# A larger ring for the expert weights, with rows picked on TensorE and turned on VectorE

### What is the reference?

```python
D_MODEL, SEQ, N_EXPERTS, TOP_K, D_FF_EXPERT = 1024, 256, 8, 2, 3584
def moe_swiglu(h, w_router, w1, w3, w2):
    t = h.reshape(b * s, d)
    top_val, top_idx = lax.top_k(jnp.dot(t, w_router).astype(jnp.float32), TOP_K)
    top_w = jax.nn.softmax(top_val, axis=-1)
    gates = jnp.einsum('tk,tke->te', top_w, jax.nn.one_hot(top_idx, N_EXPERTS, dtype=jnp.float32))
    def expert(args):
        e_w1, e_w3, e_w2, g = args          # 1024x3584, 1024x3584, 3584x1024
        hid = jax.nn.silu(t @ e_w1) * (t @ e_w3)
        return (hid @ e_w2) * g[:, None]
    y = jnp.sum(lax.map(expert, (w1, w3, w2, gates.T)), axis=0)
    ...
```

### What was edited?

The ring takes 168 KB per partition in place of 128. The order of the two column ranges is swapped: the 16 units of 768 KB come first, then 16 of 1024 KB, and w2 is now 14 units of 1024 KB. Four of the 6 KB units share a run of three 8 KB places; nine more places hold 8 KB units, so that 25 units are resident (21 places of 8 KB). To make room, constants are moved, the routing's temporary tiles are overlaid, `act_f` goes, and the area for software DMA descriptors is set to 1 KB. A partition now takes rows of a weight matrix that lie in another order (`(p c)` for `(c p)`), so that the input and the hidden values can be turned in 32x32 blocks by VectorE. The indirect gather and the store of token rows to HBM go: TensorE picks the next visit's rows from SBUF by a matmul with the selection matrix, and VectorE turns them.

```diff
-PASSES = [(0, 512), (4 * 512, 384)]
-RING = 16
+PASSES = [(0, 384), (4 * 384, 512)]
...
+        triples = [(ring_top, 2), (ring_h, 0), (raw, 0), (ring_w, 0)]
+        singles = [ring_low[:, 0, :], ring_low[:, 1, :], ring_h[:, 3, :], ring_top[:, 0, :], ring_top[:, 1, :],
+                   ring_w[:, 3, :], ring_w[:, 4, :], ring_w[:, 5, :], ring_mid[:, 0, :]]
+        FULL = NARROW_UNITS + len(singles)
...
+        PLACE_FREED_BY = (25, 26, 27, 27, 28, 29, 30, 30, 31, 32, 33, 33, 34, 35, 36, 36, 37, 38, 39, 40, 41, 42, 43, 44, 45,
+                          1, 2, 3, 5, 6, 7, 9, 10, 11, 13, 14, 15, 16, 17, 18, 19, 20, 21, 22, 23, 24)
+        def used_before(n):
+            return PLACE_FREED_BY[n] - (NV if n < FULL else 0)
...
             def load_expert_unit(n, e):
...
-                    src = src.rearrange("a (c p) n -> p (a c) n", p=P) if len(src.shape) == 3 else src.rearrange("(c p) n -> p c n", p=P)
+                src = src.rearrange("a (p c) n -> p (a c) n" if len(src.shape) == 3 else "(p c) n -> p c n", c=rows_each)
+                src = src[:, begin:begin + chunks, :]
...
                 if n == at["o1"]:
                     wait_used(sp, last_unit["ff"])
-                    for m in (0, 1):
+                    for m in (0, 1, NARROW_UNITS, NARROW_UNITS + 1):
                         load_expert_unit(m, 0)
...
-            for m in range(3, 7):
+            for m in (4, 5, 6, 7, NARROW_UNITS + 2):
                 load_expert_unit(m, 0)
-            for m in range(7, 10):
-                sp.wait_ge(lo_ready, splits_before(NS - 9 + m))
+            sp.wait_ge(*reached("m", "mixed", HEADS))
+            load_expert_unit(NARROW_UNITS + 4, 0)
+            sp.wait_ge(lo_ready, splits_before(NS))
+            for m in range(8, 12):
                 load_expert_unit(m, 0)
             sp.wait_ge(product, len(group_engine))
-            for m in range(10, RING):
+            for m in (12, 13, 14, 15, NARROW_UNITS + 3, NARROW_UNITS + 5, NARROW_UNITS + 6, NARROW_UNITS + 7):
                 load_expert_unit(m, 0)
-            for n in range(RING, NV):
-                sp.wait_ge(x_used, n - RING + 1)
+            sp.wait_ge(sem("routed"), 1)
+            load_expert_unit(FULL - 1, 0)
+            for n in range(FULL, NV):
+                sp.wait_ge(x_used, used_before(n) + 1)
                 load_expert_unit(n, 0)
...
 # VectorE, in a visit
-                        ins = nc.vector.tensor_tensor(act_f[:, t, 0:width], act_s[:, t, 0:width], bank[3 + t][:, 0:width], ALU.mult)
+                        ins = nc.vector.tensor_tensor(act_s[:, t, 0:width], act_s[:, t, 0:width], bank[3 + t][:, 0:width], ALU.mult)
                     ins.then_inc(sem("act_f_ready"), 1)
+                    dve.wait_ge(sem("act_f_ready"), v * 2 + p + 1)
+                    for t in range(groups):
+                        out = hidden_place(p, t).rearrange("p (k s) -> p k s", s=TILE)
+                        ins = nc.vector.transpose(out, block_columns(p, t))
+                    ins.then_inc(sem("act_t_ready"), 1)
...
+                    dve.wait_ge(sem("rows_picked"), v + 1)
+                    for t in range(following):
+                        ins = nc.vector.transpose(*turned_rows(t))
+                    ins.then_inc(sem("xe_ready"), 1)
...
 # GpSimd
-            for t in range(TT):
-                pool.dma_start(token_rows[t * P:(t + 1) * P, :], xs[:, TT + t, :]).then_inc(sem("token_rows_stored"), 16)
-                pool.indirect_dma_start(slot_row[0:rows, :], None, token_rows, bass.IndirectOffsetOnAxis(ap=slot_token[0:rows, 0:1], axis=0))\
-                    .then_inc(sem("slot_row_landed"), 16)
...
 # TensorE
+            def rows_of(t):
+                for tok in range(TT):
+                    for b in range(4):
+                        ins = nc.tensor.matmul(bank[t][b * TILE:(b + 1) * TILE, 0:TOK], pick[:, tok, t * TILE:(t + 1) * TILE],
+                                               token_h[:, tok, b * TOK:(b + 1) * TOK], start=tok == 0, stop=tok == TT - 1)
+                return ins
...
-                            ins = nc.tensor.transpose(bank[3 + t][:, k * P:(k + 1) * P], act_f[:, t, hidden_columns(p, k)], eye)
...
-    nc = bacc.Bacc("TRN2", target_bir_lowering=False, num_devices=1)
+    nc = bacc.Bacc("TRN2", target_bir_lowering=False, num_devices=1, dynamic_dma_scratch_size=1024)
```

More of the change, by code:

```diff
@@ L322, in build @@
         xs = sb("xs", [P, 2 * TT, D])
-        ident = sb("ident", [P, K_END])
+        with ExitStack() as ring_place:
+            ring_low = sb("ring_low", [P, 2, UW], F32, ring_place)
+        sb("ring_low_below_future", [P, 2 * UW - 2 * P])
         future = sb("future", [P, 2 * P], F32R)
-        near, strict = ident[:, K_NEAR:K_STRICT], ident[:, K_STRICT:K_NEGS]
-        negstrict = ident[:, K_NEGS:K_END]
-        eye = ident[:, 0:P]
         vec_t = sb("vec_t", [P, NVEC])
-        ones = sb("ones", [P, TOK])
         mix_gain = sb("mix_gain", [P, CH])
@@ L333, in build @@
         minus_half = sb("minus_half", [P, 8])
+        route = sb("route", [P, R_END])
+        spread = route[:, 0:4]
+        with ExitStack() as ring_place:
+            sb("kept_of_ident", [P, K_NEAR], F32, ring_place)
+            ring_mid = sb("ring_mid", [P, 1, UW], F32, ring_place)
+        ident = sb("ident", [P, K_END])
+        near, strict = ident[:, K_NEAR:K_STRICT], ident[:, K_STRICT:K_END]
+        negstrict = ident[:, K_NEGS:K_NEAR]
+        eye = ident[:, 0:P]
+        router_w = sb("router_w", [P, CH, EXP])
+        ones = sb("ones", [P, TOK])
         diag = sb("diag", [P, 2 * TT, P])
@@ L417, in build @@
         act_t = sb("act_t", [P, WIDE * FE // 4])
+        pick = sb("pick", [P, TT, SLOTS])
+        current = sb("current", [P, 6])
+        visits = sb("visits", [P, VISITS + 1, 6])
+        ids = sb("ids", [P, 16], I32)
+        with ExitStack() as routing_place:
+            logit = sb("logit", [P, TT, EXP], F32, routing_place)
+            best = sb("best", [P, TT, EXP], F32, routing_place)
+            best_i = sb("best_i", [P, TT, EXP], U32, routing_place)
+            best_f = sb("best_f", [P, TT, 2], F32, routing_place)
+            gates = sb("gates", [P, TT, 4], F32, routing_place)
+            hot = sb("hot", [P, TT, 2, EXP], F32, routing_place)
+            facts = sb("facts", [P, 6, EXP], F32, routing_place)
+            hot_gate = sb("hot_gate", [P, TT, EXP], F32, routing_place)
+            minus_one = sb("minus_one", [P, 8], F32, routing_place)
+            amount = sb("amount", [P, EXP], F32, routing_place)
+            rank = sb("rank", [P, EXP], F32, routing_place)
+            rank_tmp = sb("rank_tmp", [P, EXP, EXP], F32, routing_place)
+            key = sb("key", [P, EXP], F32, routing_place)
+            over_from = sb("over_from", [P, OVERS, EXP], F32, routing_place)
+            over = sb("over", [P, OVERS, EXP], F32, routing_place)
+            over_upto = sb("over_upto", [P, OVERS, EXP], F32, routing_place)
+            over_at = sb("over_at", [P, OVERS, EXP], F32, routing_place)
+            base_hot = sb("base_hot", [P, EXP, EXP], F32, routing_place)
+            base_tmp = sb("base_tmp", [P, EXP, 6, EXP], F32, routing_place)
+            over_hot = sb("over_hot", [P, MAXOVER, OVERS * EXP], F32, routing_place)
+            over_of = sb("over_of", [P, MAXOVER, EXP], F32, routing_place)
+            over_base = sb("over_base", [P, MAXOVER], F32, routing_place)
+            over_tmp = sb("over_tmp", [P, MAXOVER, OVERS * EXP], F32, routing_place)
+            ids_f = sb("ids_f", [P, 16], F32, routing_place)
@@ L429, in build @@
[L429 to L440, removed]
@@ L452, in build, with turned_rows @@
-        narrow_number = ident[:, K_NEGS:K_NEGS + SLOTS]
[L453 to L461, removed]
+        token_h = xs[:, TT:2 * TT, :]
+        narrow_number = ident[:, K_NEGS:K_NEGS + SLOTS]
+        ring_top = sb("ring_top", [P, 5, UW])
+        def turned_rows(t):
+            return (xe[:, :, t * TILE:(t + 1) * TILE],
+                    bank[t][:, 0:TOK].rearrange("p (i c) -> p c i", c=CH))
@@ L482, in build @@
         for p, (first, width) in enumerate(PASSES):
-            chunks = 4 * width // P
-            each = [2] * CH if p == 0 else [2, 1] * (CH // 2)
-            for j in range(CH):
+            for j in range(width // (2 * TILE)):
                 visit_units.append((2, p, j))
-                hidden_rows.append((first // P + sum(each[:j]), each[j]))
+                hidden_rows.append((first // P + 2 * j, 2))
         NV = len(visit_units)
+        NARROW_UNITS = 2 * CH
+        triples = [(ring_top, 2), (ring_h, 0), (raw, 0), (ring_w, 0)]
@@ new lines, in build, with ring_place_of @@
+        singles = [ring_low[:, 0, :], ring_low[:, 1, :], ring_h[:, 3, :], ring_top[:, 0, :], ring_top[:, 1, :],
+                   ring_w[:, 3, :], ring_w[:, 4, :], ring_w[:, 5, :], ring_mid[:, 0, :]]
+        FULL = NARROW_UNITS + len(singles)
+        def ring_place_of(n):
```

(165 more changed lines are left out.)

67 lines of the change are left out of this document (15 added, 52 removed).

### What does the profiler show before the change?

One profiled execution on the slowest core, in us unless ns is written; L12 is line 12 of the kernel. 1 busy time (PEld: TensorE's weight loads), 2 busy tenths in 40 slices (PEclk: granted clock), 3 DMA queues, 4 the chain that ended last, 5 costly groups with the idle time before them and its releaser, 6 DMA issues.

```text
span 1835.9 us, 38812 instructions
## 1 busy us (share of the span) xinstructions
PE 1731.9 (94%) x16965; PEld 1094.0 (60%) x16965; DVE 665.9 (36%) x1169; ACT 546.7 (30%) x967; POOL 64.0 (3%) x64
## 2 busy tenths in 40 slices
PE   6999999999989899999989999999999989998886
PEld 3776677886678678888865453535435343543323
DVE  3664855236776766666663001010000100000001
ACT  3435835335555645454442000000000000000001
POOL 0120000101100000000001000000000000000000
PEclk9999999999999999999999999999999999999999
DMA  8463045654345546556449999999999999999995
GB/s 333 138 219 102 3 148 177 158 149 96 55 138 142 160 135 207 184 183 211 161 172 348 338 419 424 413 424 417 425 416 424 413 424 425 415 424 418 425 425 237
DMA packets 154640, 501.41 MB, mean 273 GB/s; under 512 B 27000, under 2 KB 54048, under 8 KB 125808
## 3 DMA queue, kind: packets, MB, share of 16 engines
q1 hardware_dynamic: 151536, 491.82, 70.6%
q0 software_dynamic: 1888, 6.62, 1.1%
q10 hardware_dynamic: 1056, 0.57, 0.1%
HBM read 496.84 MB, written 2.12 MB: 272 GB/s over the span
## 4 chain that ended last, share of the span: by engine, by line
PE 71%; issue 12%; DVE 6%; ACT 4%; DMA 4%; SPq 1%; POOL 1%; ACTq 0%; POOLq 0%; DVEq 0%
PE bank L2750 21%; PE bank L2116 8%; PE bank L2743 8%; PE bank L2118 8%; PE bank L2117 8%; DMA ring_t<-in_e_w 4%; PE bank L2614 3%; PE bank L2311 2%; PE bank L2615 2%; DVE w_lo L1307 2%; SPq L791 1%; ACT w_hi L878 1%; PE bank L2360 1%; PE bank L2346 1%; PE bank L2696 1%
## 5 line engine op out<-in xcount | busy, mean ns | idle before, releaser
L1307 DVE TENSOR_TENSOR w_lo<-raw,w_hi 128x2048 fp32r<-128x2048 f32 x97 | 221.1, 2290 | 170.1 <-ACT w_hi L878 170.0
L878 ACT ACTIVATE w_hi<-raw 128x2048 fp32r<-128x2048 f32 x98 | 185.8, 1908 | 137.2 <-PE bank L2118 92.7
L2750 PE MATMUL bank<-ring_w,xe 128*32 128x512 f32 (+1 forms) x1920 | 186.5, 540 | 7.2 <-DMA ring_w<-in_e_w 7.2
L1967 DVE TENSOR_TENSOR act_f<-act_s,bank 128x512 f32<-128x512 f32 (+1 forms) x40 | 22.7, 617 | 391.1 <-PE bank L2750 391.1
L2116 PE MATMUL bank<-h_both,w_hi 128*128 128x256 f32 (+1 forms) x480 | 152.7, 318 | 3.8 <-DVE w_lo L1307 2.9
L2117 PE MATMUL bank<-h_both,w_hi 128*128 128x256 f32 (+1 forms) x480 | 149.8, 312 | 0.0
L2118 PE MATMUL bank<-h_both,w_lo 128*128 128x256 f32 (+1 forms) x480 | 149.7, 312 | 0.0
L2750 PEld LDWEIGHTS bank<-ring_w,xe 128*32 128x32 f32 x1920 | 61.5, 110 | 129.8 <-issue 108.5
L2750 PE MATMUL bank<-ring_h,xe 128*32 128x384 f32 (+1 forms) x1280 | 125.7, 540 | 1.1 <-DMA ring_h<-in_e_w 1.1
L1249 ACT ACTIVATE act_t<-bank 128x512 f32<-128x512 f32 (+1 forms) x40 | 19.2, 544 | 358.9 <-PE bank L2696 358.9
L2614 PE MATMUL bank<-h_both,w_hi 128*128 128x512 f32 x352 | 123.3, 393 | 1.0 <-DVE w_lo L1307 1.0
(11 more groups left out here) (360 smaller groups left out, 2467.0 us busy)
## 6 DMA issues: line engine op xcount, KB each, us to landing
ring_w<-in_e_w SPq DMA_DIRECT2D x72, 1024.0 KB, 25.6
ring_h<-in_e_w SPq DMA_DIRECT2D x64, 1024.0 KB, 24.3
ring_t<-in_e_w SPq DMA_DIRECT2D x48, 1024.0 KB, 21.7
raw<-in_e_w SPq DMA_DIRECT2D x40, 1024.0 KB, 25.1
ring_w<-in_e_w SPq DMA_DIRECT2D x48, 768.0 KB, 20.1
raw<-in_w SPq DMA_DIRECT2D x33, 1024.0 KB, 5.1
raw<-in_w_qkv SPq DMA_DIRECT2D x24, 1024.0 KB, 5.1
ring_h<-in_e_w SPq DMA_DIRECT2D x32, 768.0 KB, 21.5
```

The costliest lines, as they stand in the source:

```text
L878: nc.scalar.activation(w_hi[:, split_slot(m), :], raw_unit(m), ACT.Copy).then_inc(hi_ready, 1)
L1307: nc.vector.tensor_tensor(w_lo[:, split_slot(m), :], raw_unit(m), w_hi[:, split_slot(m), :].bitcast(F32), ALU.subtract).then_inc(lo_ready, 1)
L1967: ins = nc.vector.tensor_tensor(act_f[:, t, 0:width], act_s[:, t, 0:width], bank[3 + t][:, 0:width], ALU.mult)
L2750: ins = nc.tensor.matmul(bank[t if kind == 1 else 3 + t][g * TILE:(g + 1) * TILE, 0:width], xe[:, c, t * TILE:(t + 1) * TILE], w[:, g * wi ...
```

### How fast was the old version?

| what | value |
| --- | --- |
| time, median of 3 runs | 1838.7 us (1835.7 to 1840.47) |
| the profiled execution: its time, its span | 1838.35 us, 1835.9 us |
| PE busy | 1731.9 us, 94% of the span |
| DVE, ACT, POOL busy | 665.9, 546.7, 64.0 us |
| moved by DMA | 501.41 MB, mean 273 GB/s |
| median from issue to landing of a 1024 KB expert unit (ring_w) | 25.6 us |

### What was predicted before the run?

The prediction took weight transfers to bound the expert stage, through bytes landed before the rate is full and bytes still to pass. Ring 13 + gathers 6 + store 2 = 21 us off 1838.7 gave 1817 us, range 1807 to 1831.

### Faster or slower?

The edit saved 1.6% of the run time.

The changed kernel takes 1809.0 us (median of 4, 1807.1 to 1810.2) against 1838.35 us (the kernel before, median of 4): ratio 0.9843, 95% interval 0.9827 to 0.9859. It is 29 us faster; 21 us were forecast, and the time lies in the stated range.

What follows compares the result with a forecast made beforehand.

Steps and rivals of the forecast that it cites:

- The transfers set the end, TensorE does not.: Mixture of experts at the end: over all eight visits transfers are behind, running at 422 to 427 GB/s.
- The first visit loses 14 us of transfers, of which the larger ring brings back 13.: First visit, 980 to 1060 us: 5.9 MB or 14 us lost; ring of 21 MB rather than 16 gains 13 us.
- Four small units in three places.: Weight ring, first visit: four small units fill three places, so the refill keeps TensorE's pace; within the 13 us.
- The gathers cost 5 to 7 us, by their bytes and share of the engines.: Later stretch: removing 1.97 MB of row gathers, 0.9% of transfer time, gains 5 to 7 us; 6 in the sum.
- The store of token rows costs up to 2 us.: Filling stretch: removing the 1 MB token-row store gains 2 us at most.
- The turning that moves from TensorE to VectorE is off the limiting path: In the visits: moving the turning to VectorE saves some us per visit, but off the limiting path.
- the start of the first visit stays within 2 us: Start of the first visit: stays, like the tail, within about 2 us.
- Rows that lie further apart in HBM might lower the full rate.: Remaining 300 MB: a 5% lower rate would lose 35 us, giving about 1853 us; chance of slower 0.08.

### Why was the prediction right, and where its sum was short?

The main cause is the larger weight ring: with the ring of the changed kernel held to the old 16 x 1024 KB, counted in bytes, it took 1821.5 in place of 1809.0 us, so the added 5.2 MB are worth 12.4 us. The ring works through the bytes still to come. At 1105 us, just after the first of the eight visits, they are 287.3 MB in the changed kernel, 292.3 MB with the smaller ring and 296.0 MB in the kernel before, and from there to the end the transfers set the time, at a full 424 GB/s. The second cause is that the row gathers from HBM are gone: leaving them out of the kernel before took it from 1837.7 to 1828.6 us, 9 us.

What is left is the difference between the old kernel without gathers (1828.6 us) and the changed one with the old bytes in its ring (1821.5 us), some 7 us. The traces show where about 4 us of it come from: the first visit begins 1.1 us earlier and takes 111.1 us in place of 114.0. TensorE is busy all the time in that visit and sets its pace, so work taken from TensorE counts there. The transposes of the hidden values, 3.0 us of the visit, have gone to VectorE. The tokens' rows for the next visit now cost TensorE 1.9 us where finding and turning them took 1.4. The other 2 to 3 us are not assigned: the order of the units, the w2 units of full size and the order of the rows in HBM were not tried alone.

Single executions differ by 2 us or so before the first expert weight is loaded, which a comparison at a fixed time does not take out. Counted in each profile from the start of the first visit to the end of the program, the kernel before takes 846.4 us, without its gathers 836.3, the changed kernel with the old bytes in its ring 831.7 and the changed kernel 819.2: 10.1, 4.6 and 12.5 us, and the earlier start of the visit comes on top. The order of the causes is the same.

Point by point:

- *The transfers set the end, TensorE does not.* Right, from the end of the first visit on. Time follows the bytes still to come at 1105 us: in the changed kernel 287.3 MB gave 1809.0 us, and with its ring held smaller in three ways 290.2 MB gave 1815.1, 292.3 gave 1821.5 and 295.9 gave 1827.7, all without gathers.
- *The first visit loses 14 us of transfers, of which the larger ring brings back 13.* Right: 12.4 us were measured for the added 5 MB. The lead in bytes, 8.7 MB, is larger than the added space, because it also has the earlier end of the first visit in it (4.0 us, 1.7 MB at 424 GB/s). With the ring held to the old bytes, 3.7 MB of the lead remain.
- *Four small units in three places.* Right in direction. Counting each small unit as a whole place of the larger ring cost 6.0 us. Holding the changed kernel to the old number of units, 16, cost 18.7 us (1827.7 us). That is not the old ring, since the small units come first now and 16 of them are 12.6 MB where the old 16 were 16.8 MB. It is what the larger ring and the sharing of places are worth together in the new order of units: about two thirds the space, one third the sharing.
- *The gathers cost 5 to 7 us, by their bytes and share of the engines.* Too small: 9 us. Their bytes are 1.97 MB, 4.7 us at the full rate. In the 10 us of one gather, its 0.26 MB pushed out 0.59 MB of weights; the weights' own packets took more of the engines' time for each byte (93.2% for 3.66 MB, without a gather 101.2% for 4.25 MB). The Trainium skill, in "DMA: Bandwidth & Descriptors", section "Queues, rings and completion order", says that each DMA engine takes turns between the queues it has work for, a packet at a time. The trace agrees in so far as both queues share the same busy 16 engines (93.2% and 8.2%); the order of packets is not shown by any run here.
- *The store of token rows costs up to 2 us.* It cost nothing: without it and the first gather the old kernel had no fewer weights to come at 1105 us (296.3 against 296.0 MB). Both were issued before the end of the first visit, up to which TensorE and not the transfers set the pace. That this term was too high hid a part of what the others lacked.
- *The turning that moves from TensorE to VectorE is off the limiting path, and the start of the first visit stays within 2 us.* The start does: 1.1 us. The first half is wrong for the first visit, where the ring is full and TensorE is the limit: the visit became 2.9 us shorter, and the sum had nothing for it.
- *Rows that lie further apart in HBM might lower the full rate.* They did not: with the first slice, where the ring is full, and the two of the tail left out, the slices from 1105 us on have 419 to 428 GB/s, and those of the kernel before 421 to 427 (the forecast read 422), its gathers left out. The Trainium skill, same page, section "Bandwidth", gives 425 GB/s for a 16 MB load of one core whose neighbour is idle, issued there from GpSimd. The trace agrees, for loads issued from SyncE.
- *Loading more ahead.* The changed kernel has 2.7 MB more in SBUF at 980 us. By the bytes that would be a gain of 6 us, and is none: putting three 1024 KB units off until the last product of the stage before left the time at 1808.5 us. The transfers made it up within the first visit at 424 GB/s, and just after its end as much had landed as in the changed kernel.

The sum came out at 21 of 29 us because the ring was sized rightly, the gathers 3 us too low, the store 2 us too high, and the remaining 7 us were not in it. The mechanism held; that the time lies inside the range is no proof for each term.

### What carries over to other kernels?

In this kernel the streamed weights meet two limits, one after the other. While the ring is full, compute sets the pace, and there two things count: how many bytes the ring holds when that stretch ends, and how early it ends. The bytes still to come at one and the same time after it, read in both traces and divided by the full rate, give the sum of both; to tell them apart, read the end of the stretch as well. Bytes loaded ahead of the stretch did not count here: 2 MB fewer ahead of the first visit were made up within it.

When a run is held to an old size, say which size. In this kernel the old number of units and the old number of bytes are 4.2 MB apart, because the order of the units has changed, and the two runs differ by 6 us.

Small transfers in the full stream cost more here than their bytes (9 us for 4.7 us of bytes), and those before the end of the first visit, where the transfers waited for TensorE, cost nothing that lasted. So look first in which of the two a transfer falls. Where units of different size took a place of the largest size each, it cost 6 us.

### What was not expected of the hardware?

A gather of 64 rows of 4 KB (80 packets on the software queue, 0.26 MB) took 7.7 us to land in the full stream and cut the weights from 4.25 to 3.66 MB in 10 us, more than twice its own bytes, with the engines' share unchanged (101.2% and, for both queues, 101.4%). 2.07 MB less at the start of a visit of about 111 us cost about 0.9 us, counted from the start of the visit, and nothing that the medians show.
